# Placing the visitors of the eighth PSUM bank among the steps of an attention loop

## The diff under test

The host-side list is made anew. The quarters go to the first nine steps without a set and to seven steps that hold a group's logarithm on ACT. Transposes may stand 11 steps after their group's end instead of 12, and leave out steps with two sets and neighbours of other visitors; the output projections' and the sum's three parts leave out steps with two sets, so they are no longer three steps in a row. The lists of DVE, ACT and GpSimd follow.

```diff
--- before.py
+++ after.py
@@ -319,38 +319,41 @@
             assert u_next >= min(t, NA) - NE + 2
             av_at.append(here)
         NSTEP = len(av_at)
-        LN_AFTER, TR_AFTER = 8, 12
+        LN_AFTER, TR_AFTER = 8, 11
         ln_at = [min(end_step[g] + LN_AFTER, NA - 1) for g in range(NG)]
 
-        tr_step, ada_step, op_step = [0] * NG, [0] * 16, [0] * 8
-        b7_users = []
+        no_av = [t for t in range(3, NSTEP) if len(av_at[t]) == 0]
+        two_av = [t for t in range(3, NSTEP) if len(av_at[t]) == 2]
         p_last = [g for g in range(NG) if groups[g][0] == "p"][-1]
         q0_last = [g for g in range(NG) if groups[g][2] == 0][-1]
-        n_tr, n_ada, n_op, t = 0, 0, 0, 0
-        b7_next = 0
-        while n_tr < NG - 1 or n_op < 9:
-            if t >= b7_next:
-                if n_tr < NG - 1 and t >= end_step[n_tr] + TR_AFTER:
-                    tr_step[n_tr] = t
-                    b7_users.append(("tr", n_tr))
-                    n_tr += 1
-                    b7_next = t + 2
-                elif n_ada < 16 and t >= 18 + 4 * n_ada:
-                    ada_step[n_ada] = t
-                    b7_users.append(("ada", n_ada))
-                    n_ada += 1
-                    b7_next = t + 2
-                elif n_op < 8 and n_ada == 16 and n_tr > p_last and t >= tr_step[p_last] + 2 + 4 * n_op:
-                    op_step[n_op] = t
-                    b7_users.append(("op", n_op))
-                    n_op += 1
-                    b7_next = t + 3
-                elif n_op == 8 and t >= op_step[7] + 7:
-                    ss_step = t
-                    b7_users.append(("ss", 0))
-                    n_op += 1
-                    b7_next = t + 5
-            t += 1
+        ada_step = sorted(no_av[:9] + ln_at[:2] + ln_at[2:9:2] + [ln_at[7]])[:16]
+        assert len(set(ada_step)) == 16
+        taken = list(ada_step)
+        tr_step = [0] * NG
+        for g in range(p_last + 1):
+            t = end_step[g] + TR_AFTER
+            while t in two_av or any(abs(t - u) < 2 for u in taken):
+                t += 1
+            tr_step[g] = t
+            taken.append(t)
+        op_parts = []
+        g, t = p_last + 1, tr_step[p_last] + 2
+        while g < NG - 1 or len(op_parts) < 9:
+            if t in two_av:
+                t += 1
+            elif g < NG - 1 and t >= end_step[g] + TR_AFTER:
+                tr_step[g] = t
+                g, t = g + 1, t + 2
+            elif len(op_parts) < 9:
+                parts = [u for u in range(t, t + 5) if u not in two_av][:3]
+                op_parts.append(parts)
+                t = parts[2] + (4 if len(op_parts) == 8 else 2)
+            else:
+                t += 1
+        op_parts, ss_parts = op_parts[:8], op_parts[8]
+        b7_users = [u for t_, u in sorted(
+            [(ada_step[n], ("ada", n)) for n in range(16)] + [(tr_step[g], ("tr", g)) for g in range(NG - 1)]
+            + [(op_parts[j][0], ("op", j)) for j in range(8)] + [(ss_parts[0], ("ss", 0))])]
         tr_step[NG - 1] = -1
         b7_users.append(("tr", NG - 1))
         b7_before = {b7_users[i]: b7_users[i - 1] for i in range(1, len(b7_users))}
@@ -365,8 +368,8 @@
                            + [(tr_step[g] + 0.5, "mix", g) for g in range(NG - 1)]
                            + [(ada_step[n] + 0.5, "ada", n) for n in range(16)]
                            + [(ada_step[15] + 0.6, "g2", 0)]
-                           + [(op_step[j] + 2.5, "x1", j) for j in range(8)]
-                           + [(ss_step + 5.5 + 1.5 * k, "h2", k) for k in range(8)])
+                           + [(op_parts[j][2] + 0.5, "x1", j) for j in range(8)]
+                           + [(ss_parts[2] + 3.5 + 1.5 * k, "h2", k) for k in range(8)])
 
         pool_order = sorted([(end_step[g] + 2.5, "sq", g) for g in range(NG)]
                             + [(ada_step[n - 4] + 0.9, "wa", n) for n in range(4, 16)]
@@ -744,11 +747,11 @@
                     transposes(tr_step.index(t))
                 if t in ada_step:
                     ada_quarter(ada_step.index(t))
-                for part in range(3):
-                    if t - part in op_step:
-                        out_proj(op_step.index(t - part), part)
-                    if t - part == ss_step:
-                        sumsq2_all(part)
+                for j in range(8):
+                    if t in op_parts[j]:
+                        out_proj(j, op_parts[j].index(t))
+                if t in ss_parts:
+                    sumsq2_all(ss_parts.index(t))
 
 
             def sumsq2(i, m):
@@ -1007,9 +1010,9 @@
                     if ln_at[g] == t:
                         rstd_of_group(g)
                 for j in range(8):
-                    if t == op_step[j] + 5:
+                    if t == op_parts[j][2] + 3:
                         square_x1(0, j)
-                if t == ss_step + 2:
+                if t == ss_parts[2]:
                     rstd_of_block(0)
 
 
```

## What the kernel has to compute

```python
shift1, scale1, gate1, shift2, scale2, gate2 = ada_modulation(cond, w_ada, b_ada)
...
s = jnp.einsum('bhqcd,bhkcd->bhcqk', qblk, k).astype(jnp.float32) * scale
p = jax.nn.softmax(s, axis=-1)
a = p[:, :, 0] - lam * p[:, :, 1]
return jnp.einsum('bhqk,bhkd->bhqd', a.astype(v.dtype), v)
...
o = rmsnorm(o, subg) * (1.0 - lam_init)
mix = jnp.concatenate([fourier_mix(xf), o], axis=-1) @ w_out
x = x + gate1 * mix
h2 = rmsnorm(x, n2) * (1 + scale2) + shift2
x = x + gate2 * conv_glu(h2, w_gate, w_up, conv_w, conv_b, w_down)
```

## Baseline

| quantity | before |
|---|---|
| time, median of 3 (lowest to highest) | 789.99 us (789.39 to 790.21) |
| the profiled execution: its own time, its span | 790.27 us, 789.2 us |
| PE busy | 696.1 us (88%) |
| ACT busy | 359.9 us (46%) |
| DVE busy | 380.4 us (48%) |
| exponentials, L1004 | 156, 151.0 us busy, 1025 ns each |
| value matmuls, L716 | 1248, 99.2 us busy |

### Its profile

One profiled execution on the slowest core, in us unless ns is written; L12 is line 12 of the kernel. 1 busy time (PEld: TensorE's weight loads), 2 busy tenths in 40 slices (PEclk: granted clock), 3 DMA queues, 4 the chain that ended last, 5 costly groups with the idle time before them and its releaser, 6 DMA issues.

```text
span 789.2 us, 13209 instructions; the slowest of 8 cores (785.9 to 789.2 us)
## 1 busy us (share of the span) xinstructions
PE 696.1 (88%) x4522; PEld 344.9 (44%) x4522; DVE 380.4 (48%) x677; ACT 359.9 (46%) x468; POOL 132.5 (17%) x183
## 2 busy tenths in 40 slices
PE   1339788889788998898889999999999999999998
PEld 0114234344356665544554444444444444444443
DVE  0342554655536656734495875555555555211111
ACT  2326834545498888877863553333333333000000
POOL 5001237443412211300013100111111000000000
PEclk9999979999989999999999999999999999999999
DMA  8999321912375663930004941332223142131111
GB/s 220 181 204 223 65 74 36 206 34 54 107 108 94 110 102 61 205 51 2 1 2 61 165 82 28 53 48 45 46 52 54 27 74 38 32 99 53 54 64 57
DMA packets 25728, 64.58 MB, mean 82 GB/s; under 512 B 5312, under 2 KB 8896, under 8 KB 24256
## 3 DMA queue, kind: packets, MB, share of 16 engines
q0 software_dynamic: 16768, 50.34, 35.9%
q1 hardware_dynamic: 8896, 13.39, 5.1%
HBM read 93.08 MB, written 9.44 MB: 130 GB/s over the span
## 4 chain that ended last, share of the span: by engine, by line
PE 65%; ACT 10%; DVE 9%; issue 8%; DMA 6%; POOL 1%; DVEq 0%; ACTq 0%; POOLq 0%
PE ps_all L852 14%; PE ps_all L803 13%; PE ps_all L814 13%; PE ps_all L501 7%; DMA arena<-w_in 6%; ACT arena L1004 6%; PE ps_all L716 5%; PE ps_all L695 3%; PE ps_all L763 2%; PE ps_all L600 2%; PE ps_all L656 2%; DVE arena L1275 1%; PE ps_all L598 1%; ACT arena L916 1%; DVE arena L1156 1%
## 5 line engine op out<-in xcount | busy, mean ns | idle before, releaser
L1004 ACT ACTIVATE arena<-ps_all 128x1024 bf16<-128x1024 f32 x156 | 151.0, 1025 | 30.0 <-PE ps_all L696 29.5
L852 PE MATMUL ps_all<-arena 128*128 128x512 bf16 x528 | 114.1, 379 | 0.0
L814 PE MATMUL ps_all<-arena 128*128 128x512 bf16 x504 | 112.4, 379 | 0.8 <-DVE arena L1346 0.8
L803 PE MATMUL ps_all<-arena 128*128 128x512 bf16 x504 | 112.4, 379 | 0.7 <-DVE arena L1288 0.7
L716 PE MATMUL ps_all<-arena 128*128 128x129 bf16 x1248 | 99.2, 224 | 5.7 <-DVE arena L1206 3.0
L501 PE MATMUL ps_all<-arena 128*128 128x512 bf16 x336 | 85.3, 402 | 12.8 <-DMA arena<-w_in 6.7
L716 PEld LDWEIGHTS ps_all<-arena 128*128 128x128 bf16 x1248 | 73.2, 99 | 40.6 <-issue 39.5
L852 PEld LDWEIGHTS ps_all<-arena 128*128 128x128 bf16 x528 | 51.6, 98 | 62.4 <-issue 0.3
L814 PEld LDWEIGHTS ps_all<-arena 128*128 128x128 bf16 x504 | 49.2, 98 | 60.5 <-issue 1.2
L803 PEld LDWEIGHTS ps_all<-arena 128*128 128x128 bf16 x504 | 49.3, 98 | 60.4 <-issue 1.2
L1057 ACT ACTIVATE arena<-arena 128x1536 f32<-128x1536 f32 (+1 forms) x22 | 31.3, 1424 | 84.4 <-DVE arena L1349 75.6
(11 more groups left out here) (149 smaller groups left out, 804.7 us busy)
## 6 DMA issues: line engine op xcount, KB each, us to landing
arena<-w_ada POOLq DMA_DIRECT2D x24, 512.0 KB, 8.0
arena<-xT POOLq DMA_DIRECT2D x3, 2048.0 KB, 11.9
yT<-arena SPq DMA_DIRECT2D x24, 256.0 KB, 2.0
arena<-w_gate POOLq DMA_DIRECT2D x22, 256.0 KB, 5.1
arena<-w_up POOLq DMA_DIRECT2D x22, 256.0 KB, 5.9
arena<-w_down POOLq DMA_DIRECT2D x8, 704.0 KB, 9.2
arena<-w_in POOLq DMA_DIRECT2D x5, 1024.0 KB, 46.1
arena<-xT POOLq DMA_DIRECT2D x8, 512.0 KB, 38.0
```

Of the source, the lines that this page charges most:

```text
L803: ins = h.matmul(bank(ffn_bank(f, b)), wg(f)[:, k, :], hT[:, k, b * 512:(b + 1) * 512], start=(k == 0), stop=(k == 7))
L814: ins = h.matmul(bank(ffn_bank(f, 3 + b)), wu(f)[:, k, :], hT[:, k, b * 512:(b + 1) * 512], start=(k == 0), stop=(k == 7))
L852: ins = h.matmul(bank(down_bank(j)), wd[d_][:, f, :], uT[:, f, b * 512:(b + 1) * 512], start=(f == 0), stop=(f == NFC - 1))
L1004: h.activation(out=E.rearrange("p c n -> p (c n)"), in_=ps_all[:, pr[0] * 512: pr[0] * 512 + 1024], func=AF.Exp, scale=0.125).then_inc(e_o ...
```

## Expected

The prediction took PE and ACT as almost level in attention, with 26.5 us of exponentials waiting for scores as the most recoverable. Its sum was 790.0 - 6.5 + 1.5 = 785.0 us, range 780.0 to 790.2 us.

## Timing with the edit

New time over old: 0.9933, so faster.

The changed kernel takes 784.78 us (median) beside 790.1 us before: ratio 0.9933, 95% interval 0.9911 to 0.9956. One execution of each kernel fell in the chip's slow state (852.5 and 859.7 us); the fast ones alone have medians of 784.54 and 789.99 us. Its profiled execution took 785.03 us; the page's lines that answer to the table of before are these (page of the changed kernel: the span; engine totals; groups of instructions as line, engine, operation, out<-in, count | busy us, mean ns | idle before, releaser).

The account below looks back on a forecast made before the run.

Parts of the forecast that it names:

- Five pairs of groups at 1.3 us each: Attention stage, each sample/prompt pair: quarters and transposes moved to better steps save 1.3 us or so, about 6.5 us in all.
- one bad place: Worst spot, a step with two sets: 0.54 us quarter, 0.28 us copy wait, 0.68 us eviction wait; exponential 1.29 us late.
- adds PE work wherever it stands: Attention stage: the three-part output projection causes part of the exponentials' 26.5 us wait, as PE work that no placement removes.
- a late square: Stage's end: the first sum has to wait for a square only just issued; within the 1.5 us charge.
- The end charged with 1.5 us: Stage's end: projections and sums end some six steps later, eight normalized chunks crowd DVE's last dozen steps; costs 1.5 us.
- the first three would cover with 5.19 us: Tail: its first three projection units give DVE 5.19 us before PE needs it, limiting the charge to 1.5 us.
- the one that the prediction took for all (0.61 + 1.08 us): Stage's end on DVE: one normalized chunk's times, 0.61 + 1.08 us; eight chunks come to 13.5 us.
- The way to a slower kernel: DVE's backlog outlasts 5.19 us and early quarters catch weights in flight: about 793 us; chance 0.14 of over 0.2% slower.

## Looking back

### Why the prediction was right, and where it was right by luck

The kernel went from 790.1 to 784.78 us; 785.0 us was forecast. The main cause of the gain is that the waits of PE behind DVE's evictions were shortened: the change let DVE do most copies out of the shared bank ahead of an eviction, or PE ask for the bank after it. It was shown in both halves of the loop. With the transposes of eight groups alone put back to their old distance, the kernel took 790.95 us, and the first 98 steps 6.8 us more (about 3.4 us of it waiting, by an estimate from the core with the least slow clock, the rest TensorE's clock, which fell behind the waits); with one single set of transposes put back into an empty step in the second half, it took 786.63 us, the two steps around it 3.55 instead of 1.72 us. The quarters' move out of the double steps is the smaller part: with eight of them put back, the first 98 steps took 1.5 us more and the kernel 787.45 us. The shares do not add up, since a quarter in its new step gains only where the transposes' copy is already done: with the transposes put back, a quarter in its new step waited 1.85 us for that copy. Two parts of the gain have other names: 1.3 us of the first 98 steps is clock, and 1.9 us of the later ones was not taken apart by a run.

**Five pairs of groups at 1.3 us each: right kind, too large.** The prediction took one bad place, 0.54 us of quarter with 0.28 and 0.68 us of waiting, for all. The five stretches of seven steps around a pair gained 0.24, 0.89, 2.50, 0.83 and 0.38 us (medians of five cores), so that 98 steps gained 4.6 us and not 6.5. About 1.3 us of the 2.50 is clock: in the kernel before, steps 60 to 62 ran at about half the clock on six of the eight cores, these five among them, and in the changed kernel they did not (last section). And the wait did not quite go: 3.0 us of it came back as quarters waiting for the copy of the quarter before.

**The output projection "adds PE work wherever it stands": the step that failed.** The prediction gave the second half nothing. From step 98 to step 146 the changed kernel gained 5.6 us (66.6 to 61.0). Of this 3.7 us are two stretches of two steps, at steps 110 and 122, where transposes had waited 1.53 us each for a residual that DVE did in the middle of an eviction (the other 0.6 us is work that the new list puts a few steps later). The work was indeed the same; the wait was not. It stood in the kernel before's chain as DVE's eviction and residual ahead of the transposes, and was read as work. The remaining 1.9 us were not taken apart by a run. The steps of the two traces show where they lie: in the kernel before, three steps without a visitor (132, 140, 144), in which PE waited for ACT, took 2.0 us more than the 0.88 us of other such steps, and two projections waited 0.5 us each for a residual; against that, the changed kernel waits 1.4 us more at step 125 for the copy of transposes, and the first sum of squares waits 0.7 us for a late square, as the prediction had said it would. That fuller steps, too, became cheaper (two parts left steps with two sets) stands as an untested rival for about 1 us of it.

**The end charged with 1.5 us: right mechanism, wrong size.** It cost 4.2 us: 2.8 us before the tail (the output projections behind the loop) and 1.4 us in it. The prediction looked for DVE's delay at the fourth projection of the tail, which the first three would cover with 5.19 us, and there the cover held: no wait for a residual shows in the tail. PE met the delay earlier: the last but one transposes stand ahead of the tail in PE's order, and waited 4.21 us for a scaling that stood in DVE's list behind three of the eight normalized chunks of the prompts. The chunks themselves were cheaper than the one that the prediction took for all (0.61 + 1.08 us): seven of the eight took about 0.69 + 0.55 us. With five chunks moved behind the loop, nothing else changed, the kernel took 780.08 us, and the wait fell from 4.21 to 0.8 us.

**The sum.** A miss of 1.9 us in the first half, 5.6 us in the second and 2.7 us at the end, the first and the last the one way and the middle the other: the number is right because they nearly cancel. Forecast -5.0 us; by steps -4.6 - 5.6 + 0.2 + 2.8 + 1.4 = -5.8 us; by the medians -5.3 us. The way to a slower kernel that the prediction named, a backlog of DVE that outlasts its cover and early quarters that meet their weights in flight, came true in neither half: the backlog did delay PE, but ahead of the tail, and no wait of a quarter for a load shows in the stage's waits.

### What to carry to other kernels

Where several users share one PSUM bank and two engines work through fixed lists, price a user by when its predecessor's copy runs in the other engine's list, not only by the room in its own step: an empty step right behind a group's end is a poor place if that end also starts about 3 us of eviction on DVE. Freeing one link is not enough, as the wait moves to the next user: when two output projections of the kernel before were started one step earlier, two waits of 1.53 us became 3.5 us of other waits, and the kernel took 790.89 us beside 790.04. Check the whole chain of copy, user, copy. And work that is postponed to a stage's end should be followed through the lists of the engines that receive it, since it can stand, as here, in the way of one small result on which everything waits.

### What the runs showed of the hardware

A bubble costs more than itself when TensorE's clock falls behind it. Stretches of the kernel before, core 1 (window: us, PE busy and count, granted clock, DMA share, GB/s):

```profile
276.00:281.40 5.40, 4.79 (x56) 1.00 0.95 152
281.40:285.30 3.90, 2.81 (x44) 1.00 0.02 3
285.30:289.00 3.70, 3.70 (x40) 0.54 0.39 61
```

After 3.9 us in which PE was busy for 2.81, 3.7 us went at a granted clock of 0.54, which is about the lower of its two levels (1.2 of 2.4 GHz). On core 5 of the same execution it fell elsewhere:

```profile
294.80:298.80 4.00, 2.91 (x46) 1.00 0.02 4
298.80:302.30 3.50, 3.50 (x39) 0.52 0.00 0
```

Each of the eight cores had one such stretch between steps 6 and 98: six of them at steps 60 to 62, cores 5 and 7 at steps 74 to 76. With it, steps 60 to 63 took 6.34 to 6.42 us, without it 5.12 to 5.13; steps 70 to 77 took 10.06 and 8.76 to 8.86 us. So it costs 1.3 us wherever it falls. What decides between the two places is not shown: in a run of the kernel before with two output projections started one step earlier, three cores had it in the first place and five in the second, though neither place had been edited. In the changed kernel the granted clock was 1.00 on all eight cores from step 6 to the last scores, so 1.3 us of its gain in the first half is clock. The tail's 1.4 us goes the same way: in the changed kernel, core 6, the stretch behind the 4.21 us of waiting has

```profile
396.40:402.20 5.80, 1.59 (x27) 1.00 0.00 0
402.20:409.00 6.80, 6.58 (x32) 0.75 0.02 4
```

a mean clock of 0.75. From 396 to 412 us the mean was 0.89 on each of the eight cores, and it was 1.00 in the tail of the kernel before (405 to 420 us). With five of the eight normalized chunks moved behind the loop, and the wait with them gone, it was 1.00 on all eight (393 to 412 us; core 1, 399 to 412 us, below), and the tail took 31.6 us, close to the 31.5 us of before.

```profile
399.00:412.00 13.00, 12.54 (x70) 1.00 0.01 2
```
